# Stage tails by token halves, a new order of transposes behind each layer norm, and gated-delta steps moved by one hop

## The chip, the core and the metric

One core of one Trainium2 chip runs the whole program. The metric is the device time of one execution in microseconds; lower is better. Names: TensorE (PE, with PEld its weight loads), VectorE (DVE), ScalarE (ACT), GpSimd (POOL), SyncE (SP).

## What is computed

A trunk of two layers over 256 tokens of width 2048, in float32. Each layer is a mixer and an MLP, each followed by a layer norm of the scaled residual:

```python
for layer in range(DEPTH):                     # DEPTH = 2
    if layer % 2 == 0:                         # stick-breaking attention and RWKV7
        h = jnp.concatenate([o_sb, o_rw], axis=-1) @ ev_w_out[e]
    else:                                      # 32 heads, conv, chunked gated delta rule
        h = gated_deltanet(x @ od_w_in[o], ...) @ od_w_out[o]
    x = layer_norm(DN_ALPHA * x + h, ln1_g[layer], ln1_b[layer])
    x = layer_norm(DN_ALPHA * x + sq_relu_mlp(x, mlp_w1[layer], mlp_w2[layer]), ln2_g[layer], ln2_b[layer])
```

So there are four layer norms, numbered 0 to 3 in the code (the first to the last in the text). The gated delta rule solves a unit lower triangular system for every chunk of 64 tokens.

## The kernel before, in words

**Weights.** All products are made from a high and a low part of both operands: three matmuls (high x high, high x low, low x high) for one float32 product. The weights come in *units*: 256 rows by 384 or 512 columns, eight units to a panel. SyncE loads a unit into `raw` (L330), ScalarE casts it to the high part `wh` (L904, `split`), VectorE subtracts to get the low part `wl` (L1412, `split`), and TensorE uses both (`unit`, L392). `wh` and `wl` have four slots (RING), and a slot is free again when TensorE has counted `unit_used`. ScalarE and VectorE work LEAD = 2 units or more ahead.

**Modes of a unit.** In mode A (L425 to L431) the tokens are the stationary operand: for each of the two token halves (128 tokens each), six matmuls of 512 columns add to one PSUM bank of the half; a unit is 12 matmuls. Output projections and the second MLP matrix use it, so a panel's result is 128 x 1024 in two banks. In mode B (L419) and mode E (L411, first MLP matrix) the weights are stationary and the tokens move.

**Order of work.** Each engine runs a list written out by hand. `interleave` (L121, ScalarE and VectorE) and `drive` (L444, TensorE) mix a *mixer*, a generator that does one step of other work per hop, with the units. A tuple such as HOPS_MLP or HOPS1W says how many shares of the units belong to each hop. The queues are in order, so a wait in a mixer's step holds the units queued behind it. `interleave` also calls a `hook` when a panel's last unit is done: VectorE adds the panel to the residual `xres` (`add_residual`, L1466, which counts `evacuated` for the bank) and, in the last round of a stage, takes `bn_stats` of both token halves (L1478).

**The layer norm.** After the last panel of a stage `layer_norm(k)` aggregates the statistics of both token halves (L1490) on VectorE, and ScalarE makes 1/sqrt(var + eps) (L942, L944). `ln_tile` (L1494) then normalises one of eight tiles r of 128 tokens x 512 columns (column block c = r // 2, token half t = r % 2) with two operations (L1499, L1503), and counts `x_ready`. These tiles are turned by `new_x`: TensorE transposes the tile (`turn`, L476 and L483), ScalarE casts the result to the high part `aTh` (L931), and VectorE makes the low part (`low`, L1441), counting `xlo`. The next stage's units read these, k rows 512c to 512c + 511 from both token halves, that is tiles 2c and 2c + 1. `new_x` is the mixer of the next stage's first four hops, of two units each on TensorE. TensorE turns tiles 0 to 3 in hop 0, 4 and 5 in hop 1, 6 and 7 in hop 2, and at the end of hop y waits for 2y + 2 low parts (L491):

```python
for y, tiles in enumerate((range(0, 4), range(4, 6), range(6, 8), ())):
    for r in tiles:
        turn(r)
    pe.wait_ge(S("xlo"), 8 * k + 2 * y + 2)
    yield
```

After the last norm VectorE normalises the eight tiles, and SyncE stores each (L337 to L341).

**The end of a stage.** After the first mixer the last four units are the last unit of each of the four output panels (L691; VectorE's `out_hook`, L1756). Panel j uses bank pair 0 or 1, so its unit waits for the add of panel j - 2. After the second mixer the last eight units are two of each panel (L890, L2029). In an MLP each panel of the second matrix has its own bank pair and all its eight units in turn (`mlp`, L695 and L1764).

**The gated-delta groups.** `mix1` runs eight times, one a group of four value heads, beside 24 to 32 units (HOPS1W; the first hops have 1.5 units each, those of the levels half a unit). On VectorE: after the convolution a bound of the sigmoid's argument (L1887), an empty hop, then the scores masked and the values gated (L1892 to L1904, waits for `kq` of TensorE and `sig_v` of ScalarE), At (L1912), the first inverse and its block transpose (L1919 to L1926, counts `X1_ready`), then levels 1 to 6. On TensorE: scores (L757), decay logs (L766), transposes of the values (L774, waits for the masked scores), an empty hop, and the first level (`a_times_x`, L790), which waits for `X1_ready` (L795).

## Time and profile before

| | us |
|---|---|
| median of 3 runs (lowest to highest) | 2978.5 (2976.15 to 2980.04) |
| profiled execution, its own time | 2979.19 |
| its span | 2977.5 |
| PE busy / DVE busy / ACT busy | 2908.2 / 1843.6 / 1447.9 |
| mean granted clock of TensorE | 0.992 |
| start of the add at the end of the stage before norm 0, 1, 2, 3 | 563.3, 1284.7, 2238.1, 2960.3 |

The span is what the profiler saw of that execution; it lies 1.7 us inside the execution's own time. Busy time of PE is the sum of matmuls that overlap in the pipeline, so 98% says only that there is nearly always one in flight. The granted clock is 1 at TensorE's high level (2.4 GHz) and 0.5 at the low one (1.2 GHz).

### The profile page before, as it was taken

What the parts mean: (1) busy time and instruction counts of PE and PEld (TensorE: products, weight loads), DVE (VectorE), ACT (ScalarE), POOL (GpSimd) and SP (SyncE); (2) the same over time, 40 slices, a digit from 0 to 9 for tenths busy, and PEclk for the clock granted to TensorE, in tenths of its full rate; (3) what the DMA queues carried; (4) which work ended last, traced back from release to release, by engine and by line L of the source; (5) the groups of instructions that cost most, each with busy time, mean ns of one, the idle gap of its engine ahead of it and who ended that gap; (6) DMA issues with size and microseconds to landing.
All of it is one profiled execution on the core that took longest, in us unless ns stands there. A gap on an engine that the chain in (4) does not pass through costs nothing.

```text
span 2977.5 us, 53693 instructions
## 1 busy us (share of the span) xinstructions
PE 2908.2 (98%) x20900; PEld 2529.5 (85%) x20900; DVE 1843.6 (62%) x2535; ACT 1447.9 (49%) x2249; POOL 15.0 (1%) x31
## 2 busy tenths in 40 slices
PE   8999999899999999999999999999999999999997
PEld 8888897788888888889889987999877888888886
DVE  5777776755555555565667666566667555455565
ACT  5544544343443434435666664466654444344442
POOL 0000000000000000000000000000000000000000
PEclk9999999999999999999999999999999999999999
DMA  7433444565555556544344444534445555555553
GB/s 266 120 115 115 119 133 147 188 204 195 186 191 191 187 191 192 194 154 135 128 135 136 142 142 142 190 130 143 139 173 181 193 191 185 195 187 191 191 188 110
DMA packets 156765, 493.82 MB, mean 166 GB/s; under 512 B 15600, under 2 KB 50416, under 8 KB 155296
## 3 DMA queue, kind: packets, MB, share of 16 engines
q1 hardware_dynamic: 153488, 475.33, 49.2%
q0 software_dynamic: 2800, 14.94, 1.3%
q8 instruction: 149, 2.44, 0.4%
q10 hardware_dynamic: 288, 0.79, 0.1%
q14 instruction: 40, 0.33, 0.0%
HBM read 488.89 MB, written 2.10 MB: 165 GB/s over the span
## 4 chain that ended last, share of the span: by engine, by line
PE 89%; DVE 6%; ACT 3%; issue 1%; DMA 0%; DVEq 0%; ACTq 0%; SPq 0%
PE pp L430 43%; PE mp L430 12%; PE pp L414 8%; PE mp L414 8%; PE pp L416 4%; PE mp L416 4%; DVE wl L1412 1%; PE mp L836 1%; PE mp L790 1%; PE mp L805 1%; ACT wh L904 1%; PE mp L842 1%; PE mp L782 1%; DVE xres L1499 0%; PE mp L573 0%
## 5 line engine op out<-in xcount | busy, mean ns | idle before, releaser
L1412 DVE TENSOR_TENSOR wl<-raw,wh 128x1024 fp32r<-128x1024 f32 (+1 forms) x936 | 1101.7, 1184 | 825.2 <-ACT wh L904 824.3
L904 ACT CAST wh<-raw 128x1024 fp32r<-128x1024 f32 (+1 forms) x936 | 944.7, 1018 | 887.5 <-PE pp L430 295.6
L430 PE MATMUL pp<-aT,wh 128*128 128x256 f32 x3680 | 707.6, 292 | 11.6 <-DVE wl L1412 11.6
L430 PEld LDWEIGHTS pp<-aT,wh 128*128 128x128 f32 x3680 | 575.1, 192 | 30.1 <-issue 19.7
L430 PE MATMUL pp<-aT,wl 128*128 128x256 f32 x1840 | 521.5, 283 | 0.0
L414 PE MATMUL pp<-aT,wh 128*128 128x512 f32 x1024 | 364.1, 400 | 0.5 <-issue 0.4
L430 PE MATMUL pp<-wh,hTh 128*128 128x512 f32 x896 | 358.0, 400 | 2.9 <-DVE wl L1412 1.5
L414 PE MATMUL mp<-aT,wh 128*128 128x512 f32 x1024 | 359.1, 396 | 0.0
L430 PEld LDWEIGHTS pp<-aT,wl 128*128 128x128 f32 x1840 | 353.3, 192 | 0.0
L430 PE MATMUL pp<-wh,hTl 128*128 128x512 f32 x896 | 349.5, 390 | 0.0
L430 PE MATMUL pp<-wl,hTh 128*128 128x512 f32 x896 | 349.2, 390 | 0.0
L416 PE MATMUL pp<-aT,wl 128*128 128x256 f32 x1024 | 287.3, 281 | 0.0
L416 PE MATMUL mp<-aT,wl 128*128 128x256 f32 x1024 | 285.6, 279 | 0.0
L414 PEld LDWEIGHTS pp<-aT,wh 128*128 128x128 f32 x1024 | 194.2, 190 | 48.5 <-issue 2.1
L414 PEld LDWEIGHTS mp<-aT,wh 128*128 128x128 f32 x1024 | 192.2, 188 | 46.2
L430 PEld LDWEIGHTS pp<-wh,hTh 128*128 128x128 f32 x896 | 168.2, 188 | 40.9 <-DVE wl L1412 3.2
L430 PE MATMUL mp<-wh,hTh 128*128 128x512 f32 x512 | 199.2, 389 | 0.0
L430 PE MATMUL mp<-wl,hTh 128*128 128x512 f32 x512 | 199.2, 389 | 0.0
L430 PE MATMUL mp<-wh,hTl 128*128 128x512 f32 x512 | 199.2, 389 | 0.0
L430 PEld LDWEIGHTS pp<-wh,hTl 128*128 128x128 f32 x896 | 168.2, 188 | 35.9
L430 PEld LDWEIGHTS pp<-wl,hTh 128*128 128x128 f32 x896 | 168.4, 188 | 33.2 <-issue 0.5
L416 PEld LDWEIGHTS pp<-aT,wl 128*128 128x128 f32 x1024 | 194.9, 190 | 0.1
(307 smaller groups left out, 3051.0 us busy)
## 6 DMA issues: line engine op xcount, KB each, us to landing
raw<-in_w_dram SPq DMA_DIRECT2D x800, 512.0 KB, 3.4
raw<-in_w_dram SPq DMA_DIRECT2D x136, 384.0 KB, 3.5
ws<-in_ln_dram POOLq DMA_DIRECT2D x8, 1024.0 KB, 7.7
xres<-in_x_dram POOLq DMA_DIRECT2D x1, 2048.0 KB, 11.6
out_dram<-xres SPq DMA_DIRECT2D x8, 256.0 KB, 2.0
ws<-in_lora_dram POOLq DMA_DIRECT2D x8, 192.0 KB, 4.4
xres<-in_xt_dram POOLq DMA_DIRECT2D x2, 512.0 KB, 7.9
ws<-in_c_dram POOLq DMA_DIRECT2D x1, 576.0 KB, 7.2
```

Source lines behind the costliest of these rows:

```text
L414: mm(o, wh[:, slot, kk, c], aT[:, k, :, :].rearrange("p a b -> p (a b)"), start=first is not None and kk == 0, stop=False, skip_group_chec ...
L416: last = mm(o[:, 0:T], wl[:, slot, kk, c], ah[:, k, :], start=False, stop=end and kk == 1, skip_group_check=True)
L430: last = mm(o, lhs, rhs, start=opens and m == 0, stop=end and kk == 1 and m == 2, skip_group_check=True)
L782: last = nc.tensor.transpose(mb[2][:, h * P:(h + 1) * P], Xc[:, 2 * h:2 * h + 2, :].rearrange("p c t -> p (c t)"), ident)
L790: last = mm(mb[hf][half(c), h * P:h * P + 32], At[half(hf), c, h, half(hf)], Xp[:, :, 0, :], start=h == 0, stop=True, skip_group_check=True)
L805: last = mm(mb[2 + c][half(hf), h * P:h * P + 32], XTc[half(c), h, hf, :], Yn1[half(c), 4 * hf + h, :], start=h == 0, stop=True, skip_grou ...
L836: last = mm(bank[:, h * P:(h + 1) * P], lhs[:, h, :], rhs[:, h, :], start=h == 0, stop=True, skip_group_check=True)
L842: last = mm(bank[:, j * T:(j + 1) * T], lhs[:, j, :], rhs[:, 2 * j:2 * j + 2, :], start=j == 0, stop=True, skip_group_check=True)
L904: nc.scalar.copy(wh[:, q % RING, :, 0:width], raw[:, q, :, 0:width]).then_inc(S("hi_ready"), 1)
L1412: tt(wl[:, q % RING, :, 0:width], raw[:, q, :, 0:width], f(wh[:, q % RING, :, 0:width]), ALU.subtract).then_inc(S("lo_ready"), 1)
```

## The change

- **Tails by token halves.** A new function `tail` on TensorE works the last units of a stage in another order: the first token half of each unit, then the second half of each. It holds the last two units of the stage, in the last MLP the last four. After the first half it counts `tail`; `unit_used` is counted in the second half. VectorE's new `tail` adds, takes statistics and aggregates one token half at a time. After half 0 it normalises tile 0 at once (after the last norm's half all four tiles of the half). ScalarE's `layer_norm` becomes `norm_scale`, for one half.
- **Order of the turns.** TensorE turns tiles 2y and 2y + 1 in hop y, y = 0 to 3, and waits at the end of the hop for 2y + 2 low parts, as before. ScalarE's casts and VectorE's tiles and low parts follow: VectorE's hop 0 holds low 0, norm 1, norm 2, low 1; hop y after that norm 2y + 1, low 2y, low 2y + 1, norm 2y + 2.
- **Stores.** The eight output tiles are stored half by half.
- **Gated delta.** On VectorE the empty hop of `mix1` moves from behind L1887 to behind L1926, so the steps between run one hop earlier.
- **Start-up.** The semaphores `masks_in` and `c0_in` become one; both were waited for by both engines. In a short form of the kernel that stops after the first norm (stop == 1, not used here) the calls move likewise.

```diff
+TAILS = (0, 2, 3, 4)
...
             for r in range(8):
-                c, t = divmod(r, TT)
+                t, c = divmod(r, 4)
...
+            def tail(n, act, units):
...
+                ah, al = act
+                for t in range(TT):
+                    c = slice(t * P, (t + 1) * P)
+                    for u, buf, ks, first, opens, ends in units:
+                        if t == 0:
+                            if first is not None:
+                                pe.wait_ge(S("evacuated"), first)
+                            pe.wait_ge(S("lo_ready"), n * UNITS + (u + 1 + UNITS))
+                        o = ring[buf][:, t * WIDE:(t + 1) * WIDE]
+                        for kk, k in enumerate(ks):
+                            slot = u % RING
+                            for m, (lhs, rhs) in enumerate(((ah[:, k, c], wh[:, slot, kk, :]), (ah[:, k, c], wl[:, slot, kk, :]),
+                                                            (al[:, k, c], wh[:, slot, kk, :]))):
+                                last = mm(o, lhs, rhs, start=opens and kk == 0 and m == 0, stop=ends and kk == 1 and m == 2,
+                                          skip_group_check=True)
+                        if t:
+                            last.then_inc(S("unit_used"), 1)
+                        elif ends:
+                            last.then_inc(S("tail"), 1)
...
             def drive(one, units, u0=0, mixer=None, hops=()):
...
-                for y, tiles in enumerate((range(0, 4), range(4, 6), range(6, 8), ())):
-                    for r in tiles:
-                        turn(r)
+                for y in range(4):
+                    turn(2 * y)
+                    turn(2 * y + 1)
...
             pe.wait_ge(S("mix0_out"), GROUPS)
-            drive(blocks(P_OUT0, B_OUT0 + 4, "A", H, (0, 1, 0, 1), WIDE, per=1, u0=28, k0=14), 4, 28)
+            drive(blocks(P_OUT0, B_OUT0 + 4, "A", H, (0, 1, 0, 1), WIDE, per=1, u0=28, k0=14), 2, 28)
+            tail(P_OUT0, H, [(30, 0, (14, 15), B_OUT0 + 7, True, True), (31, 1, (14, 15), B_OUT0 + 8, True, True)])
             if stop == 1:
...
             def mlp(n0, b0, k):
-                def body(f, mixer=None):
+                def body(f, mixer=None, late=0):
                     n, b = f * 8 + n0, f * 8 + b0
                     drive(blocks(n, b, "E", A, (0, 1, 0, 1), WIDE), 4 * UNITS, 0, mixer, HOPS_MLP[:28])
-                    for u in range(4 * UNITS):
+                    for u in range(4 * UNITS - late):
                         j, q = divmod(u, UNITS)
...
+                    if late:
+                        tail(n, H, [(8 * UNITS - late + q, 3, (KT - 2 * late + 2 * q, KT - 2 * late + 2 * q + 1), None, False,
+                                     q == late - 1) for q in range(late)])
...
                 body(0, then(new_x(k), 24))
-                with pe.Fori(1, FG) as f:
+                with pe.Fori(1, FG - 1) as f:
                     body(f)
+                body(FG - 1, late=2 if k == 1 else 4)
...
             pe.wait_ge(S("mix1_out"), 16)
-            drive(blocks(P_OUT1B, B_OUT1B + 4, "A", H, (0, 1, 0, 1), WIDE, per=2, u0=24, k0=12), 8, 24)
+            drive(blocks(P_OUT1B, B_OUT1B + 4, "A", H, (0, 1, 0, 1), WIDE, per=2, u0=24, k0=12), 6, 24)
+            tail(P_OUT1B, H, [(30, 1, (12, 13), B_OUT1B + 8, True, False), (31, 1, (14, 15), None, False, True)])
             mlp(P_MLP1, B_MLP1, 3)
...
-                for tiles in (range(0, 4), range(4, 6), range(6, 8), ()):
+                for tiles in ((0, 1), (2, 3), (4, 5), (6, 7)):
                     for r in tiles:
                         c, t = divmod(r, TT)
+                        if r == 1:
+                            norm_scale(k - 1, 1)
                         if r < 7:
...
-                norm(0)
+                low(0)
                 norm(1)
-                for r in range(4):
-                    norm(r + 2)
+                norm(2)
+                low(1)
+                yield
+                for r in (2, 4, 6):
+                    norm(r + 1)
                     low(r)
-                yield
-                for r in range(4, 6):
-                    norm(r + 2)
-                    low(r)
-                if k in (1, 3):
...
-                    dve.wait_ge(S("x_ready"), 8 * k)
-                    dve.sem_inc(S("ws_free"), 1)
-                yield
-                low(6)
-                low(7)
-                yield
-                yield
+                    low(r + 1)
+                    if r < 6:
+                        norm(r + 2)
+                    elif k in (1, 3):
...
+                        dve.wait_ge(S("x_ready"), 8 * k)
+                        dve.sem_inc(S("ws_free"), 1)
+                    yield
...
+            def tail(k, n, b, panels):
...
+                dve.wait_ge(S("evacuated"), b + 2)
+                for t in range(TT):
+                    for x, (j, buf, u) in enumerate(panels):
+                        o, add = xres[:, t, j * WIDE:(j + 1) * WIDE], ring[buf][:, t * WIDE:(t + 1) * WIDE]
+                        if t == 0:
+                            dve.wait_ge(S("tail"), TAILS[k] + x + 1)
+                            st(tt(o, o, add, ALU.add))
+                            st.settle()
+                        else:
+                            used(n, u)
+                            tt(o, o, add, ALU.add).then_inc(S("evacuated"), 1)
+                            dve.wait_ge(S("evacuated"), b + x + 3)
+                        st(nc.vector.bn_stats(stats[:, t, j, :], o))
+                    st.settle()
+                    nc.vector.bn_aggr(mv[:, t, :], stats[:, t, :, :].rearrange("p c s -> p (c s)")).then_inc(S("ln_var"), 1)
+                    dve.wait_ge(S("ln_in"), 32 * (k + 1))
+                    dve.wait_ge(S("ln_var"), TT * k + t + 1)
+                    if t == 0 and k < 3 and stop != 1:
+                        ln_tile(k, 0)
+                    elif k == 3 or stop == 1:
+                        for c in range(4):
+                            ln_tile(k, TT * c + t)
...
-            def out_hook(n, b, bufs, per, u0, scale, stat):
+            def out_hook(n, b, bufs, per, u0, scale, stat, panels=4):
...
                         add_residual(b + j, j, bufs[j], scale, stat)
-                return [per * j + per - 1 for j in range(4)], hook
+                return [per * j + per - 1 for j in range(panels)], hook
...
             st.leave_straight()
-            interleave(None, (), 4, wide(P_OUT0), *out_hook(P_OUT0, B_OUT0 + 4, (0, 1, 0, 1), 1, 28, False, True), stop != 1,
+            interleave(None, (), 4, wide(P_OUT0), *out_hook(P_OUT0, B_OUT0 + 4, (0, 1, 0, 1), 1, 28, False, True, 2), stop != 1,
                        begun=True, u0=28)
-            layer_norm(0)
+            tail(0, P_OUT0, B_OUT0 + 6, [(2, 0, 30), (3, 1, 31)])
             if stop == 1:
-                for r in range(8):
-                    ln_tile(0, r)
                 return
...
                             add_residual(f_ * 8 + (b0 + j), j - 4, j - 4, mixer is not None, last)
-                    interleave(mixer, HOPS_MLP, 8 * UNITS, wide(n), [UNITS * j + UNITS - 1 for j in range(8)], hook, ahead,
-                               begun=True, wait=2)
+                    interleave(mixer, HOPS_MLP, 8 * UNITS, wide(n), [UNITS * j + UNITS - 1 for j in range(8 - last)], hook,
+                               ahead, begun=True, wait=2)
                 body(0, True, False, then(new_x(2 * k + 1), 56))
...
                 body(FG - 1, k == 0, True)
+                tail(2 * k + 1, (FG - 1) * 8 + n0, (FG - 1) * 8 + (b0 + 7), [(3, 3, 8 * UNITS - 1)])
             mlp(P_MLP0, B_MLP0, 0)
-            layer_norm(1)
             st.leave_straight()
...
                 bounded(E1[:, 4:8, :], qkv[:, 4:8, :])
-                yield
                 yield
...
                                     Q0.rearrange("p a t -> p (a t)")).then_inc(S("X1_ready"), 1)
+                yield
                 yield
...
             dve.sem_inc(S("ws_free"), 1)
-            interleave(None, (), 8, wide(P_OUT1B), *out_hook(P_OUT1B, B_OUT1B + 4, (0, 1, 0, 1), 2, 24, False, True), True, begun=True, u0=24)
-            layer_norm(2)
+            interleave(None, (), 8, wide(P_OUT1B), *out_hook(P_OUT1B, B_OUT1B + 4, (0, 1, 0, 1), 2, 24, False, True, 3), True, begun=True, u0=24)
+            tail(2, P_OUT1B, B_OUT1B + 7, [(3, 1, 31)])
             mlp(P_MLP1, B_MLP1, 1)
-            layer_norm(3)
-            for r in range(8):
-                ln_tile(3, r)
```

## Rows read from the trace of the kernel before

**Rows 1.** The page: engines' busy time; DMA issues (count, KB each, median us to landing).

```profile
PE 2908.2 (98%) x20900; PEld 2529.5 (85%) x20900; DVE 1843.6 (62%) x2535; ACT 1447.9 (49%) x2249; POOL 15.0 (1%) x31
...
ws<-in_ln_dram POOLq DMA_DIRECT2D x8, 1024.0 KB, 7.7
```

**Rows 2.** Waits of TensorE over the span (us in total, times, longest us).

```profile
PE mp L483 <- DVE xres L1503: 19.8, 12, 5.2
...
PE mp L790 <- DVE ws L1926: 7.5, 8, 1.2
```

**Rows 3.** Timeline at the second norm (start us, us, engine line op, [idle before]).

```profile
1281.52 0.39 PE L430 MATMUL mp<-wh,hTl 128*128 128x512 f32 x1
...
1284.67 1.22 DVE L1474 TENSOR_TENSOR xres<-xres,mp 128x1024 f32<-128x1024 f32 x1 [3.08 <-PE mp L430]
...
1289.34 1.11 PE L483 MATMUL mp<-cc,xres 128*128 128x128 f32 x4 [4.71 <-DVE xres L1503]
...
1295.05 0.78 PE L430 MATMUL pp<-aT,wh 128*128 128x256 f32 x2
```

**Rows 4.** Timeline of the second and third pair of turns behind the first norm.

```profile
581.83 0.47 PE L414 MATMUL pp<-aT,wh 128*128 128x512 f32 x1
...
587.46 1.04 PE L483 MATMUL mp<-cc,xres 128*128 128x128 f32 x8
...
588.25 0.47 PE L414 MATMUL pp<-aT,wh 128*128 128x512 f32 x1
...
588.71 1.29 DVE L1441 TENSOR_TENSOR aT<-mp,aT 128x512 fp32r<-128x512 f32 x2 [1.42 <-ACT aT L931]
```

**Rows 5.** Timeline at the first norm.

```profile
559.67 1.29 DVE L1478 BATCH_NORM_STATS2 ws<-xres 128x6 f32<-128x512 f32 x2
...
567.96 1.11 PE L483 MATMUL mp<-cc,xres 128*128 128x128 f32 x4 [5.24 <-DVE xres L1503]
...
573.67 0.78 PE L414 MATMUL pp<-aT,wh 128*128 128x512 f32 x1
```

**Rows 6.** Timeline at the third norm.

```profile
2236.14 1.29 DVE L1478 BATCH_NORM_STATS2 ws<-xres 128x6 f32<-128x512 f32 x2
...
2248.43 0.78 PE L414 MATMUL pp<-aT,wh 128*128 128x512 f32 x1
```

**Rows 7.** Timeline of VectorE at the last norm.

```profile
2960.33 1.22 DVE L1474 TENSOR_TENSOR xres<-xres,mp 128x1024 f32<-128x1024 f32 x1 [8.52 <-PE mp L430]
...
2963.40 0.75 DVE L1499 SCALAR_TENSOR_TENSOR xres<-xres,small,ws 128x512 f32<-128x512 f32 x1
...
2974.34 0.75 DVE L1503 SCALAR_TENSOR_TENSOR xres<-xres,small,ws 128x512 f32<-128x512 f32 x1
```

**Rows 8.** Timeline of one gated-delta group (g=1), from the scores to the first level.

```profile
1493.39 1.22 DVE L1412 TENSOR_TENSOR wl<-raw,wh 128x1024 fp32r<-128x1024 f32 x1 [3.36 <-ACT wh L904]
...
1495.44 1.06 ACT L1215 ACTIVATE ws<-ws 128x1024 f32<-128x1024 f32 x1
...
1509.77 0.28 PE L430 MATMUL pp<-aT,wl 128*128 128x256 f32 x1
...
1510.94 0.67 PE L790 MATMUL mp<-ws 64*64 64x32 f32 x32 [0.89 <-DVE ws L1926]
```

**Rows 9.** Windows (PE, PEld, DVE, ACT, POOL busy; granted clock; DMA share, GB/s); timeline.

```profile
576.00:580.00 4.00, 4.00 (x21) 3.41 (x21) 3.96 (x6) 0.54 (x1) 0.00 (x0) 0.82 0.02 3
1296.00:1300.00 4.00, 4.00 (x30) 4.00 (x29) 3.96 (x7) 1.92 (x3) 0.00 (x0) 0.80 0.00 0
2250.00:2254.00 4.00, 4.00 (x16) 3.42 (x15) 3.96 (x6) 1.29 (x2) 0.00 (x0) 0.58 0.00 0
...
575.10 0.63 PE L414 MATMUL pp<-aT,wh 128*128 128x512 f32 x1
...
575.74 0.63 PE L414 MATMUL pp<-aT,wh 128*128 128x512 f32 x1
```

More of the change, by code:

```diff
@@ L937, in used, with norm_scale @@
                 act.wait_ge(S("unit_used"), n * UNITS + (u + 1 + RING))
-            def layer_norm(k):
-                for t in range(TT):
-                    act.wait_ge(S("ln_var"), TT * k + t + 1)
-                    st(go(rstd[:, t:t + 1], mv[:, t, 1:2], ACT.Ln, bias=eps_ln))
-                    st.settle()
-                    go(rstd[:, t:t + 1], rstd[:, t:t + 1], ACT.Exp, scale=-0.5).then_inc(S("ln_rstd"), 1)
+            def norm_scale(k, t):
+                act.wait_ge(S("ln_var"), TT * k + t + 1)
+                st(go(rstd[:, t:t + 1], mv[:, t, 1:2], ACT.Ln, bias=eps_ln))
+                st.settle()
+                go(rstd[:, t:t + 1], rstd[:, t:t + 1], ACT.Exp, scale=-0.5).then_inc(S("ln_rstd"), 1)
             for n in (1, 2):
@@ L1162, in _ @@
             mlp(P_MLP0, B_MLP0, 0)
-            layer_norm(1)
+            norm_scale(1, 0)
             st.leave_straight()
@@ L1391, in _ @@
             interleave(None, (), 8, wide(P_OUT1B), (), nothing, True, begun=True, u0=24)
-            layer_norm(2)
+            norm_scale(2, 0)
             mlp(P_MLP1, B_MLP1, 1)
-            layer_norm(3)
+            norm_scale(3, 0)
+            norm_scale(3, 1)
         @block.vector
@@ L1485, in sigmoid_tail @@
                 st.settle()
-            def layer_norm(k):
-                st.settle()
-                for t in range(TT):
-                    nc.vector.bn_aggr(mv[:, t, :], stats[:, t, :, :].rearrange("p c s -> p (c s)")).then_inc(S("ln_var"), 1)
-                dve.wait_ge(S("ln_in"), 32 * (k + 1))
-                dve.wait_ge(S("ln_var"), TT * (k + 1))
             def ln_tile(k, r):
```

14 lines of the change are left out of this document (6 added, 8 removed).

## The prediction

> **What bounds the kernel.** I read the page first [rows 1]: TensorE is busy for 98% of the 2977.5 us, so a change pays only where it takes away time in which TensorE stands still, works at the low clock, or is done while the end still waits. The list of TensorE's waits [rows 2] names the two places that the change touches. The first is the turn of the normalised rows (L483), which waited 19.8 us for VectorE in 12 waits (4 at each of the three layer norms that a stage follows). The second is L790, the first level of the gated-delta solve, 7.5 us in 8 waits (one a group). A third is not in that list, since no matmul follows it: the last layer norm and its stores. The timelines of these four places [rows 3, 5, 6, 7], of one gated-delta group [rows 8] and of the clock [rows 9] carry the sum. The profiled execution took 2979.19 us around its span; the median of the runs shown is 2978.5, 0.7 us lower.
>
> **Tail by token halves, middle norm (after the first MLP).** Now the sums of the first token half are complete one unit's time earlier: the 12th matmul from the end starts at 1281.52 and ends at 1281.91, while TensorE ends at 1284.63 (1289.34 less its wait of 4.71) [rows 3]. From the end of the sums to the first turn VectorE and ScalarE took those 4.71 us. Of these, the add (1.22) and the two statistics (1.29 [rows 5]) are halved and one of two aggregations goes: 3.4 us are left. The first turn then starts at 1285.3, not 1289.34. But the second turn comes later after the first than now: add, statistics, aggregation of half 1, the low part of turn 0 and the norm of tile 1 stand between, 0.7 + 0.7 + 0.4 + 0.6 + 1.5, about 3.9 us. From there, transposes and hand-over 1.1, cast 0.6 and low part 0.7 make 2.5. The first unit of the next stage, which needs turns 0 and 1 alone, starts 6.4 us after the first turn, at 1291.7. Before, it was 1295.05 [rows 3]: **-3.4 us**.
>
> **First norm (after the first mixer).** VectorE is the late one there: it is still at statistics until 560.9 [rows 5]. Two half panels follow (1.3 each), then aggregation and one tile (1.9): first turn at 565.6 instead of 567.96. Two more half panels delay the second turn by 1.3 over the case above, so the first unit starts 7.7 us later, at 573.2 against 573.67: **-0.4 us**. TensorE's own tail gets 1.3 us longer, since unit 31's first half waits for the bank ahead of unit 30's second half; that ends at about 564, ahead of the turn, and costs nothing. The norm's weights are 7.7 us on the way in the median [rows 1] and are asked for ahead of the last four units, of 2.7 us each.
>
> **Third norm (after the second mixer).** VectorE is free of the third panel at 2237.4 [rows 6]; 3.4 us more give the first turn at 2240.7, and another 6.4 the first unit at 2247.1 instead of 2248.43: **-1.4 us**.
>
> **The new order of the turns.** In the kernel before, four turns came in hop 0, two in hop 1, two in hop 2, and the wait at the end of each hop was for low parts of the hop before: it never held TensorE. Now hop y turns tiles 2y and 2y+1 and waits at once for their own low parts, since the hop's units read them. What that takes is measured: two turns start at 587.46, matmuls go on at 588.25 (0.79), and the two low parts are done at 588.71 + 1.29 = 590.00 [rows 4]. That is 2.54 after the start, with 0.05 to restart 2.6, where 0.8 was paid. So each of hops 1, 2 and 3 stands 1.8 us: nine times, **+16.2 us**. VectorE has normalised the tiles by then (two units take 5.63 [rows 4]; in a hop of 8.2 it has two low parts, two norms of a tile and two splits, 7.8 us in all), with 0.3 to spare, so nothing is added by it. And the pair that was turned in the shadow of the wait at the start is now turned in the open: 3 x 0.8, **+2.4 us**.
>
> **The last norm.** Four units are halved, so half 0 is complete two units' time, 5.4 us, before TensorE's end at 2960.29, at 2954.9. Before, VectorE started there with the add at 2960.33, the first tile at 2963.40, and was done at 2974.34 + 0.75 = 2975.1, eight tiles of 1.46 us [rows 7]. Now: first tile 1.8 after 2954.9, four tiles until 2962.5, half 1's add, statistics and aggregation 1.8, four tiles until 2970.2. **-4.9 us**; the stores behind them run as before. ScalarE splits the last unit's weights one unit time ahead of its first half, and waits for nothing new.
>
> **The gated-delta steps.** The steps from the masked scores to the first inverse run one hop earlier, and the pause stands ahead of the levels. Before, TensorE's last matmul ahead of L790 started at 1509.77, the next could have at 1509.89, and L790 started at 1510.94: 1.05 us lost, of which the wait names 0.89 [rows 8]. Eight groups give 7.5 named [rows 2] and 1.3 of restarts; in the last group 0.6 at L774 goes too. The masked scores now start right behind the split that ends at 1494.6, and the operation after them needs ScalarE's last exponential, done at 1496.5 [rows 8]; weight splits behind it come out 1.0 us later than before. TensorE uses them over 2 us after that, so the cover holds; if it failed, 1 us a group would be lost. The inverse is then ready about 2 us before TensorE asks. **-9.4 us**, between 0 and 9.4.
>
> **The clock.** TensorE's granted clock falls to the low level (1.2 GHz) while it waits at a norm and comes back in the first units after: a mean of 0.82 over 576 to 580 is 1.4 us at 0.5, so it rose at about 577.4; in the same way at 1297.6 and 2253.4. A pair of matmuls takes 0.64 us at the low level [rows 9] and 5.63/16 = 0.35 at the high one [rows 4]. The low stretches after the first unit's start were thus 3.8, 2.6 and 4.9 us at the three norms. Now the turns are further apart, and the first unit follows an idle stretch; I give each 1 us more of the low level at nearly half speed, **+1 us**, bounds -1 and +4 (the low stretches as long again would cost 5).
>
> The two merged start-up semaphores change no order: both engines waited for both loads before. 0.
>
> **Sum:** -3.4 - 0.4 - 1.4 + 16.2 + 2.4 - 4.9 - 9.4 + 1 = +0.1 on 2979.19. Against the median 2978.5 the same sum gives 2978.6; I take 2979.0, between them. That is no change: about 0.2%, 6 us, is what a measurement of this kernel can tell. The form of the result is what I am surest of: large terms of both signs that cancel. Chance **0.68**, its own range 2973 to 2985.
>
> **Rivals.** (a) *The stalls trip the clock* (slower). TensorE stands 1.8 us in each 8, three times in a row, right after its clock came back. For it: the clock fell at every norm's wait of about 5 us. Against: it stayed at full in all shorter waits, the 0.89 at L790 [rows 8] among them. A fall costs up to 10 us at the low level, 4.6 us; one at each norm makes +14, **2993**. It decides from two falls on. Chance 0.08. The Trainium skill (TensorE: Matmul & The Clock Gate, "A second HAM failure mode: psum-queue depth-cycling") has it that frequent short idling between groups of matmuls can make the clock go up and down; by that rule it would be 2993, by the rows 2979, and no row here shows such a fall.
> (b) *The earlier gated-delta steps stop VectorE ahead of the splits* (slower). At hop 4 VectorE now waits for TensorE's scores and ScalarE's sigmoid while two units' splits are queued behind. If TensorE catches up with the splits, the 9.4 is taken back: **2988**. For it: the splits do come later. Against: over 2 us of slack. Chance 0.08.
> (c) *The hop waits are cheaper than measured* (faster): ScalarE and VectorE stand ready, so turn, cast and low part could run closer. Without the nine stalls it would be **2963**. Against: the 2.54 us were measured with both idle ahead of it. Chance 0.06.
> (d) *The starts find the clock still up* (faster): the turns now fall into the wait and break it. No low stretch after the first units would save the 11.3 us of it at 0.45 (1 - 0.35/0.64), 5.1, and the 1 us that I added, and three second turns at the full clock come 0.35 sooner (0.8 to the cast, not 1.1): 7.1 less, **2972**. Against: the clock fell with turns in the wait before, too. Chance 0.10.
>
> Range: 2971.5 to 2987, which takes in (d) and the forecast with its bounds and stops short of (b). Faster by over 0.2%: (c), (d), 0.16. Within: 0.68. Slower: (a), (b), 0.16.
>
> **What would show it.** In the list of waits: L414 and L430 waiting for the low part (L1441's line) nine times for about 1.8 us, L790 without a wait. In the timeline: the first turn 2 to 4 us after TensorE's end at the first two norms, the first unit 6 to 8 us after the first turn; the last tile some 10 us after TensorE's end instead of 15. I am wrong if the nine waits are absent, if L790 still waits, or if the granted clock shows a second fall behind a norm.

## The result and the profile after

The changed kernel took 2983.3 us (median of 20 runs, 2980.5 to 2985.4), the kernel before 2979.7 on the same chip (20 runs, 2975.1 to 2984.5): ratio 1.0015, 95% interval 1.0008 to 1.0021. That is 3.5 us more, where the prediction's sum was +0.1; it is inside the 0.2% that it called no change, but on its slow side. The time itself is 4.3 us above the forecast of 2979.0. Of all executions in this document one, of the kernel with the turns between the units (below), ran at a mean granted clock of 0.669 and took 3974.7 us; it does not count in the ratio there. The two profiled executions differ by 4.65 us (2979.19 and 2983.84; spans 2977.5 and 2982.2).

The page of the changed kernel, against [rows 1]: TensorE's busy time is the same to about 0.1%, norm weights no later.

```profile
PE 2911.4 (98%) x20900; PEld 2531.0 (85%) x20900; DVE 1845.5 (62%) x2540; ACT 1449.2 (49%) x2249; POOL 15.0 (1%) x31
...
ws<-in_ln_dram POOLq DMA_DIRECT2D x8, 1024.0 KB, 7.4
```

TensorE's waits (us in total, times, longest us), against [rows 2]. The turn is now L508, VectorE's low part L1475, the mode E matmuls L416 and L418, those of mode A and the narrow units L432 and L462, the first level L820.

```profile
PE mp L508 <- DVE xres L1528: 14.4, 5, 4.5
PE pp L432 <- DVE wl L1446: 13.5, 7, 9.6
PE pp L416 <- DVE aT L1475: 12.2, 8, 1.6
PE pp L432 <- DVE aT L1475: 6.1, 4, 1.6
PE pp L462 <- DVE xres L1506: 2.8, 2, 1.9
```

The two lines of L1475 are the new waits: twelve, of which three are the starts of a stage and nine the hops. L820 is not in the list, where L790 stood with 7.5 us. Here is one hop whole, in the timeline (start us, us, engine line op, idle before), against [rows 4]:

```profile
589.58 1.03 PE L508 MATMUL mp<-cc,xres 128*128 128x128 f32 x8
590.22 1.07 ACT L964 CAST aT<-mp 128x512 fp32r<-128x512 f32 x2 [5.39 <-PE mp L508]
590.84 1.29 DVE L1475 TENSOR_TENSOR aT<-mp,aT 128x512 fp32r<-128x512 f32 x2 [1.90 <-ACT aT L964]
...
592.18 0.50 PE L416 MATMUL pp<-aT,wh 128*128 128x512 f32 x1 [1.56 <-DVE aT L1475]
```

Two turns, two casts and two low parts: 2.60 us from 589.58 to 592.18. All nine pairs took 2.59 to 2.60.

The first norm, against [rows 5]: the turns are 5.2 us apart, and the first unit starts where it did.

```profile
560.06 0.50 PE L462 MATMUL pp<-wh,hTh 128*128 128x512 f32 x1 [1.92 <-DVE xres L1506]
565.95 0.66 PE L508 MATMUL mp<-cc,xres 128*128 128x128 f32 x4
571.12 1.12 PE L508 MATMUL mp<-cc,xres 128*128 128x128 f32 x4 [4.51 <-DVE xres L1528]
573.64 0.79 PE L416 MATMUL pp<-aT,wh 128*128 128x512 f32 x1 [1.40 <-DVE aT L1475]
```

The second norm, against [rows 3] (add of half 0, the two turns, the first unit), and the third, against [rows 6]:

```profile
1289.75 0.69 DVE L1540 TENSOR_TENSOR xres<-xres,mp 128x512 f32<-128x512 f32 x1 [0.42 <-PE mp L462]
...
1293.17 0.66 PE L508 MATMUL mp<-cc,xres 128*128 128x128 f32 x4 [0.81 <-DVE xres L1528]
1297.02 0.66 PE L508 MATMUL mp<-cc,xres 128*128 128x128 f32 x4 [3.19 <-DVE xres L1528]
1299.08 0.80 PE L432 MATMUL pp<-aT,wh 128*128 128x256 f32 x2 [1.40 <-DVE aT L1475]
...
2242.83 0.66 PE L508 MATMUL mp<-cc,xres 128*128 128x128 f32 x4 [2.73 <-DVE xres L1528]
...
2249.20 0.79 PE L416 MATMUL pp<-aT,wh 128*128 128x512 f32 x1 [1.40 <-DVE aT L1475]
```

The last norm, against [rows 7]: VectorE starts with half 0 (2964.41) while TensorE still works at half 1 (its last matmul 2969.36 + 0.39), and the last tile starts at 2979.00, done 10.0 us after TensorE instead of 14.8.

```profile
2964.41 0.69 DVE L1540 TENSOR_TENSOR xres<-xres,mp 128x512 f32<-128x512 f32 x1 [3.14 <-PE mp L462]
...
2969.36 0.39 PE L462 MATMUL mp<-wh,hTl 128*128 128x512 f32 x1
...
2979.00 0.75 DVE L1528 SCALAR_TENSOR_TENSOR xres<-xres,small,ws 128x512 f32<-128x512 f32 x1
```

A gated-delta group (g=1), against [rows 8]: VectorE's transpose that makes the first inverse is done at 1517.66, and the level starts at 1519.76, right behind the matmuls.

```profile
1516.95 0.71 DVE L1974 STREAM_TRANSPOSE ws<-ws 128x512 f32<-128x512 f32 x1
...
1519.55 0.28 PE L432 MATMUL pp<-aT,wl 128*128 128x256 f32 x1
1519.76 0.67 PE L820 MATMUL mp<-ws 64*64 64x32 f32 x32
```

The windows (busy time of PE, PEld, DVE, ACT, POOL; granted clock; DMA share, GB/s), against [rows 9]: the second, fourth and fifth fall in the time after the first units of the three norms, the third is the hop shown above, at full clock. The first is new and is taken up below.

```profile
560.00:564.00 4.00, 3.94 (x11) 3.10 (x12) 3.86 (x8) 0.00 (x0) 0.00 (x0) 0.60 0.96 394
576.00:580.00 4.00, 4.00 (x19) 3.45 (x19) 1.61 (x3) 0.00 (x0) 0.00 (x0) 0.77 0.79 253
589.00:593.00 4.00, 2.44 (x18) 2.02 (x17) 2.13 (x4) 2.78 (x4) 0.00 (x0) 1.00 0.51 149
1304.00:1308.00 4.00, 4.00 (x32) 4.00 (x32) 0.00 (x0) 0.00 (x0) 0.00 (x0) 0.89 0.24 94
2252.00:2256.00 4.00, 4.00 (x20) 3.43 (x20) 1.17 (x2) 0.00 (x0) 0.00 (x0) 0.77 0.81 261
```

**By stretches.** The same event in both traces gives the offset of the changed kernel; the difference of two offsets is what a stretch gained or lost. The predicted column adds the prediction's terms that fall in the stretch, the clock's +1 spread over the three norms. The changed kernel came to the first norm 0.37 us late (the statistics that start at 556.09 before start at 556.46), ahead of everything that the change touches there, so the first stretch is -0.4 of the norm's own and +0.4 from ahead of it.

| stretch, up to | before | after | stretch | predicted |
|---|---|---|---|---|
| first unit after norm 0 | 573.67 | 573.64 | -0.03 | -0.4 |
| last hidden panel of the first MLP | 1199.88 | 1207.62 | +7.77 | +6.5 |
| first unit after norm 1 | 1295.05 | 1299.08 | -3.71 | -3.4 |
| first level of group 0 | 1417.51 | 1427.30 | +5.76 | +5.4 |
| first level of group 7 | 2159.03 | 2161.06 | -7.76 | -8.2 |
| first unit after norm 2 | 2248.43 | 2249.20 | -1.26 | -1.4 |
| last hidden panel of the second MLP | 2875.54 | 2885.00 | +8.69 | +6.5 |
| end of the last tile | 2975.09 | 2979.75 | -4.80 | -4.9 |
| sum | | | +4.66 | +0.1 |

Six of the eight are within 0.5 us. The two MLPs lost 1.3 and 2.2 us more than forecast, and that is most of what is left over.

**Where that is.** A panel of eight mode E units has two paces. These are starts of VectorE's add that ends a panel, in the changed kernel (first and third block of hidden panels of the first MLP) and in the kernel before (first and second block):

```profile
608.77 1.22 DVE L1821 TENSOR_TENSOR ws<-ws,pp 128x1024 f32<-128x1024 f32 x1
...
631.38 1.22 DVE L1821 TENSOR_TENSOR ws<-ws,mp 128x1024 f32<-128x1024 f32 x1
...
963.49 1.21 DVE L1821 TENSOR_TENSOR ws<-ws,pp 128x1024 f32<-128x1024 f32 x1
...
985.68 1.22 DVE L1821 TENSOR_TENSOR ws<-ws,mp 128x1024 f32<-128x1024 f32 x1
```

```profile
601.90 1.21 DVE L1772 TENSOR_TENSOR ws<-ws,pp 128x1024 f32<-128x1024 f32 x1
...
624.09 1.21 DVE L1772 TENSOR_TENSOR ws<-ws,mp 128x1024 f32<-128x1024 f32 x1
...
778.08 1.22 DVE L1772 TENSOR_TENSOR ws<-ws,pp 128x1024 f32<-128x1024 f32 x1
...
800.69 1.21 DVE L1772 TENSOR_TENSOR ws<-ws,mp 128x1024 f32<-128x1024 f32 x1
```

The distance is 22.61 or 22.19 us, in both kernels, with no wait of TensorE and a granted clock of 1.00. It stays the same between all four adds of a block. Before, the four blocks of each MLP were short, long, long, short; after, long, long, short, long and four times long. What this cost can be read off the first blocks. From the first unit to the add of the last hidden panel they took 94.79 and 95.38 us before, 102.97 and 103.20 after: 8.2 and 7.8 more. Hops and turns are 6.2 of each (three pairs at 2.60, less two at 0.79), and 1.7 is four panels of 0.42 at the long pace. The other six blocks added 0.5 in all: one more of them was long. (From the last add of a block to that of the next took 177.4 to 177.9 us at the long pace and 175.9 to 176.6 at the short one, 1.4 between the means, with some tenths of a spread.) So the paces are some 4 of the 4.66 us. Whether they belong to the change or to that execution needed runs.

### The profile page after: what moved, and what is told of

It is laid out like the page before. It is cut to its first block, busy times and chain, and to the rows that moved or that the text cites. A ratio compares the mean times of both kernels' runs of the same rounds, so it can differ in the third digit from the quotient of the medians.

```text
span 2982.2 us, 53566 instructions
## 1 busy us (share of the span) xinstructions
PE 2911.4 (98%) x20900; PEld 2531.0 (85%) x20900; DVE 1845.5 (62%) x2540; ACT 1449.2 (49%) x2249; POOL 15.0 (1%) x31
## 4 chain that ended last, share of the span: by engine, by line
PE 91%; DVE 5%; ACT 2%; issue 1%; DMA 0%; DVEq 0%; ACTq 0%; SPq 0%
PE pp L432 45%; PE mp L432 11%; PE pp L416 8%; PE mp L416 8%; PE pp L418 4%; PE mp L418 4%; PE mp L866 1%; DVE wl L1446 1%; PE mp L835 1%; PE mp L820 1%; PE mp L872 1%; PE mp L812 1%; DVE aT L1475 1%; PE mp L787 0%; PE mp L796 0%
## 5 line engine op out<-in xcount | busy, mean ns | idle before, releaser
L432 PE MATMUL pp<-aT,wh 128*128 128x256 f32 x3680 | 708.0, 292 | 18.0 <-DVE wl L1446 11.9
L432 PEld LDWEIGHTS pp<-aT,wh 128*128 128x128 f32 x3680 | 575.3, 192 | 37.7 <-issue 19.8
L432 PE MATMUL pp<-aT,wl 128*128 128x256 f32 x1840 | 521.5, 283 | 0.0
L416 PE MATMUL pp<-aT,wh 128*128 128x512 f32 x1024 | 366.7, 402 | 12.2 <-DVE aT L1475 12.2
L416 PE MATMUL mp<-aT,wh 128*128 128x512 f32 x1024 | 361.7, 398 | 0.0
L432 PEld LDWEIGHTS pp<-aT,wl 128*128 128x128 f32 x1840 | 353.4, 192 | 0.0
L432 PE MATMUL pp<-wh,hTh 128*128 128x512 f32 x880 | 351.5, 399 | 1.5 <-DVE wl L1446 1.5
L432 PE MATMUL pp<-wh,hTl 128*128 128x512 f32 x880 | 343.3, 390 | 0.0
L432 PE MATMUL pp<-wl,hTh 128*128 128x512 f32 x880 | 343.0, 390 | 0.0
L418 PE MATMUL pp<-aT,wl 128*128 128x256 f32 x1024 | 288.8, 282 | 0.0
L418 PE MATMUL mp<-aT,wl 128*128 128x256 f32 x1024 | 287.1, 280 | 0.0
L416 PEld LDWEIGHTS pp<-aT,wh 128*128 128x128 f32 x1024 | 194.3, 190 | 62.5 <-DVE aT L1475 14.4
L416 PEld LDWEIGHTS mp<-aT,wh 128*128 128x128 f32 x1024 | 192.4, 188 | 47.6
L432 PEld LDWEIGHTS pp<-wh,hTh 128*128 128x128 f32 x880 | 165.2, 188 | 38.2 <-DVE wl L1446 3.2
L418 PEld LDWEIGHTS pp<-aT,wl 128*128 128x128 f32 x1024 | 195.2, 191 | 0.2
L432 PEld LDWEIGHTS pp<-wh,hTl 128*128 128x128 f32 x880 | 165.2, 188 | 35.2
L418 PEld LDWEIGHTS mp<-aT,wl 128*128 128x128 f32 x1024 | 193.3, 189 | 0.0
L432 PEld LDWEIGHTS pp<-wl,hTh 128*128 128x128 f32 x880 | 165.3, 188 | 32.5 <-issue 0.5
L432 PE MATMUL mp<-wh,hTh 128*128 128x512 f32 x488 | 189.8, 389 | 0.0
L432 PE MATMUL mp<-wl,hTh 128*128 128x512 f32 x488 | 189.8, 389 | 0.0
```

The costliest lines, as they stand in the source:

```text
L416: mm(o, wh[:, slot, kk, c], aT[:, k, :, :].rearrange("p a b -> p (a b)"), start=first is not None and kk == 0, stop=False, skip_group_chec ...
L418: last = mm(o[:, 0:T], wl[:, slot, kk, c], ah[:, k, :], start=False, stop=end and kk == 1, skip_group_check=True)
L432: last = mm(o, lhs, rhs, start=opens and m == 0, stop=end and kk == 1 and m == 2, skip_group_check=True)
```

## The experiments

All edits are to the kernel before or after, shown as short diffs. Times are medians, with the ratio to the kernel before on the same chip.

### The gated-delta step alone

Kernel before, with only the empty hop moved from ahead of the masked scores to behind the first inverse:

```diff
                 bounded(E1[:, 4:8, :], qkv[:, 4:8, :])
                 yield
-                yield
...
                                     Q0.rearrange("p a t -> p (a t)")).then_inc(S("X1_ready"), 1)
                 yield
+                yield
```

> The kernel before with one edit: the empty hop of the gated-delta mixer moved behind the first inverse. Theory (the step lands in slack): the wait at L790 goes in all eight groups, each group's period falls by 1.0 us as in the changed kernel, nothing new waits: 8 us less than before. Rival (VectorE stopped ahead of the weight splits takes part of it back): 0 to 4 us less, with new waits of TensorE for the low weight part in the groups.

2970.25 us, ratio 0.997 (0.9958 to 0.9982): -9.1, where 8 was expected. The wait of L790 is gone from the list. The term of -9.4 holds, and rival (b), that VectorE would fall behind with the splits, falls.

### The changed kernel with the old order of the turns

```diff
-                for y in range(4):
-                    turn(2 * y)
-                    turn(2 * y + 1)
+                for y, tiles in enumerate((range(0, 4), range(4, 6), range(6, 8), ())):
+                    for r in tiles:
+                        turn(r)
```

and the same order on ScalarE and VectorE.

> The changed kernel with the old order of the turns (four, two, two, none) on all three engines; tails by halves and the moved gated-delta hop kept. Theory (nine waits of 1.6 to 1.8 us and three pairs of turns in the open cost 18 us): the nine waits for low parts go, first units start within 1 us of the changed kernel's at the first and third norm, and the time is 14 to 15 us less than before, 18 less than the changed kernel. Rival (the loss against my sum is in TensorE's pace or in its clock, and the turn order costs little): within 4 us of the changed kernel.

2967.24 us, ratio 0.9959 (0.9947 to 0.9972): -12.1, and 16.0 less than the changed kernel; 14 to 15 and 18 were expected. By the medians the tails add 3 us of gain to the gated-delta step. Not one wait of a matmul for the low part is in its list. The first unit behind norm 0 starts at 574.84, 1.2 us later than in the changed kernel.

### The new order of the turns alone

Kernel before, with the order of the changed kernel on the three engines (the diff above reversed, on the kernel before).

> The kernel before with the new order of the turns alone. Theory: nine waits of TensorE for the low parts, 1.6 us each by the list, three pairs of turns in the open, and starts 0.7 us later as the first low part waits for its turn: 20 us more than before (18 to 22). Rival (the early first turn hides them or the waits replace others): 0 to 8 us more.

3001.81 us, ratio 1.0074 (1.0061 to 1.0087): +22.5. Its waits:

```profile
PE mp L483 <- DVE xres L1502: 23.2, 6, 5.2
...
PE pp L414 <- DVE aT L1441: 12.2, 8, 1.6
...
PE pp L430 <- DVE aT L1441: 6.1, 4, 1.6
```

The same twelve waits for low parts as in the changed kernel. The median is just above the 18 to 22 that were expected. Without halved tails the first unit behind norm 0 starts at 574.88, 1.2 us later than before (0.45 of it from ahead of the norm); by the traces all three norms start 0.7 to 0.8 later. So the price of the order is 18.6 in hops and turns, 2.3 in these late starts and the rest in long panels (seven of eight blocks). Together with the runs above, the three parts do not simply add: -9.1 and +22.5 make +13.4, the change came to +3.5, so by the medians the tails are worth 9.9 us with the new order and 3.0 with the old one. These medians hold paces too. The three starts and the last tile alone, read in the traces as above, changed by -12.5 through the tails with the new order and by -6.3 with the old one. So with the new order the tails give some 6 us more. The new order is what lets the first unit start before tile 3 is normalised; it pays far more than that for it.

### The turns between the units

The changed kernel, with each pair turned by TensorE between the two units of the hop before, so that casts and low parts run beside a unit:

```diff
+                turn(0)
+                turn(1)
                 for y in range(4):
-                    turn(2 * y)
-                    turn(2 * y + 1)
                     pe.wait_ge(S("xlo"), 8 * k + 2 * y + 2)
                     yield
+                    if y < 3:
+                        turn(2 * y + 2)
+                        turn(2 * y + 3)
+                    yield
```

and one unit a step in TensorE's hops there.

> The changed kernel with TensorE's turns moved half a hop ahead: the pair for the next two units is turned between the two units of this hop, and only the low parts are waited for at the hop's end. Theory: a unit of 2.8 us hides the 1.8 us of cast and low part, the nine waits go, VectorE's 7.8 us a hop against TensorE's 6.4 leave at most 1 us at a hop: 13 to 16 us less than the changed kernel, 10 to 12 less than before. Rival (VectorE is the bound of these hops, so the wait only moves): 0 to 6 us less than the changed kernel, with waits for low parts or for the tiles' norm in hops 2 and 3.

2969.68 us, ratio 0.997 (0.9959 to 0.9982): -9.7, or 13.6 less than the changed kernel. Of the waits for low parts only the starts are left, but TensorE's turns wait more often for VectorE's norms (L1530), 11 times instead of 5:

```profile
PE mp L508 <- DVE xres L1530: 18.3, 11, 4.5
PE pp L416 <- DVE aT L1477: 2.8, 2, 1.4
```

```profile
586.08 0.66 PE L508 MATMUL mp<-cc,xres 128*128 128x128 f32 x4 [0.75 <-DVE xres L1530]
```

VectorE's and ScalarE's order is that of the changed kernel, so the place of TensorE's turns decides the waits for low parts. The six new waits, of 0.59 to 0.75 us, are 4.1 in all: to that extent the rival, that the wait only moves, came true. The nine waits (16.2 by the forecast) and two first blocks at the short pace (3.4), less these six with their restarts, are about the 13.6.

### One hop wait

The kernel with the old order of the turns (2967.24 us), with the last pair turned a hop later, where its units read it:

```diff
-                for y, tiles in enumerate((range(0, 4), range(4, 6), range(6, 8), ())):
+                for y, tiles in enumerate((range(0, 4), range(4, 6), (), range(6, 8))):
```

> The kernel with the tails and the gated-delta step of the change but the old order of the turns (2967.24 us), except that the last pair of tiles is turned one hop later, in the hop whose units read it, so that TensorE waits once a norm for its own low parts. The term of the sum: 3 waits of 1.6 to 1.8 us, the two turns themselves were in the open before too: +5. Theory 'a hop wait sets the slow pace of the units behind it' (periods of a panel of 22.6 us instead of 22.2 in the first block of hidden panels of both MLPs): both first blocks slow, +3.4 more, 2975 to 2976 in all. Rival 'the pace has nothing to do with the waits': first blocks at 22.2, 2972.

2971.17 us, ratio 0.9975 (0.9966 to 0.9985); the profiled span is 2972.2, against 2965.2 of the kernel that it was made from. The three waits are there (in mode E twice, in the narrow units once):

```profile
PE pp L416 <- DVE aT L1475: 3.1, 2, 1.6
...
PE pp L432 <- DVE aT L1475: 1.6, 1, 1.6
```

Both first blocks ran at 22.61 us a panel, as the first theory said, and so did all the other six. In the first MLP the trace shows the pace change at the wait. The rows are L416's 128x512 matmuls ahead of it and behind it (duration in ns, minimum, median, maximum; first and last start; the 501 is the one that starts behind the wait), with the wait between:

```profile
L416 PE MATMUL pp<-aT,wh x19: 392/395/395, 584.9 to 591.2; 128*128 128x512 f32 x19
```

```profile
596.90 0.50 PE L416 MATMUL pp<-aT,wh 128*128 128x512 f32 x1 [1.56 <-DVE aT L1475]
```

```profile
L416 PE MATMUL pp<-aT,wh x16: 395/398/501, 596.9 to 602.3; 128*128 128x512 f32 x16
```

In the second MLP the matmuls were at the long pace before the wait already (from 2252.8, behind a pair of turns; the wait ends at 2266.4), so there it set nothing. The profiled execution was the slowest of ten (2973.87; the fastest 2967.93), so it doesn't tell how the first blocks ran in the median one. The median, 2971.2, is nearer to the rival's 2972 than to the first theory's 2975; it was measured on another chip than the 2967.24, and by ratios the difference is 0.0016, 4.8 us, with both intervals 0.001 either way, so the time alone does not tell them apart.

### Both kernels once more

No edit; a second profiled execution of each.

> The changed kernel once more, for the pace of its eight blocks of hidden panels (first profile: slow, slow, fast, slow in the first MLP, four times slow in the second). Theory 'the pace is set by the program': the same pattern of 22.6 and 22.2 us a panel. Rival 'it is drawn anew in each execution': another pattern, and a span that differs by 1.7 us for each block that changes.

> The kernel before once more, for the same question (first profile: fast, slow, slow, fast in both MLPs). By the program: the same. Drawn anew: another pattern, span 2977.5 plus or minus 1.7 us for each block that changes.

Spans 2984.1 and 2975.6. After: all eight blocks long. Before: short, long, short, short, then long, long, short, short. The patterns differ from those of the first executions, so the pace is not fixed by the program alone: it differs by execution, or by chip (on which one the first profiles were taken is not known). The spans moved with the counts: one more long block and +1.9 us, one fewer and -1.9. But the draw is not even. Over all profiled executions, by the same reading of VectorE's adds:

| | first block of an MLP long | all blocks long |
|---|---|---|
| with hop waits (changed kernel twice, new order alone, one hop wait, tail by units) | 10 of 10 | 36 of 40 |
| without (kernel before twice, gated-delta step, old order, turns between units, best version) | 1 of 12 | 27 of 48 |

The second block was long in all 22 MLPs. Chips do not explain the first column: the four kernels profiled on one chip give 2 of 2 with hop waits (new order alone) and 0 of 6 without.

The starts of the matmuls inside the first panels show where the pace is set. Once the clock is back it never changes between two interruptions by turns; at an interruption it can change either way. Behind a pair of turns with a wait for low parts (a gap of 2.95 us between two 512-column matmuls) in the first blocks of the 22 MLPs it was long in 22 of 26 cases, behind a pair without any wait (a gap of 1.14) in 4 of 22. With the new order alone, in the second MLP, the four stretches behind norm 2 were short, long, short, long. So a hop wait makes the long pace likely and not certain, and what counts for the block is the stretch behind the last turns.

### The first norm's tail by units

In the tail behind norm 0, unit 31 waits for the bank (1.92 us, the first line at 560.06 above) ahead of unit 30's second half. The edit works that tail unit by unit; VectorE's order stays:

```diff
-                for t in range(TT):
-                    c = slice(t * P, (t + 1) * P)
-                    for u, buf, ks, first, opens, ends in units:
+                steps = [(t, x) for x in units for t in range(TT)] if n == P_OUT0 else [(t, x) for t in range(TT) for x in units]
+                if True:
+                    for t, (u, buf, ks, first, opens, ends) in steps:
+                        c = slice(t * P, (t + 1) * P)
```

> The changed kernel with the tail of the first norm alone worked unit by unit (unit 30 half 0, half 1, then unit 31 half 0, half 1), so that unit 31 reaches its bank 1.35 us later. Theory 'the wait of 1.92 us for the bank trips the clock': the wait is 0.6 us, the low stretch of 3.4 us at 561 is gone, the first turn comes 0.6 to 1.3 us earlier, but the low stretch behind the first units may be 10.2 us again in place of 6.8, so that the whole stays within 1.5 us of the changed kernel (2983.3). Rival 'the fall comes from the norm, not from this wait': low stretches as in the changed kernel.

2982.89 us, ratio 1.0016 (1.0006 to 1.0026). The wait of 1.92 us and the low clock behind it are gone; waits of 0.87 and 0.56 are left, as in the kernel before. From its list of waits, and its window:

```profile
PE pp L463 <- DVE xres L1507: 1.4, 2, 0.9
```

```profile
560.00:564.00 4.00, 2.57 (x12) 1.77 (x10) 3.79 (x8) 0.22 (x1) 0.00 (x0) 1.00 0.95 387
```

The first unit starts at 573.13, 0.5 us earlier than in the changed kernel, but that is no gain of the edit: the whole trace is 0.5 us ahead when it comes to the norm. From the statistics of the panel before last to the first unit it is 17.17 us here and 17.18 in the changed kernel:

```profile
555.96 1.29 DVE L1511 BATCH_NORM_STATS2 ws<-xres 128x6 f32<-128x512 f32 x2
...
573.13 0.79 PE L416 MATMUL pp<-aT,wh 128*128 128x512 f32 x1 [1.40 <-DVE aT L1476]
```

```profile
556.46 1.29 DVE L1510 BATCH_NORM_STATS2 ws<-xres 128x6 f32<-128x512 f32 x2
```

VectorE is the late one at this norm, so what TensorE does sooner there comes to nothing; the expected 0.6 to 1.3 us at the first turn did not come. The low clock came in one piece of 10.2 us (566.9 to 577.1) instead of two of 3.4 and 6.8, as the expectation held possible, and ended 4.0 us into the first units, against 4.2. As forecast the whole moves by less than can be measured.

### The best version

The old order of the turns and the tail by units together.

> The best candidate: the changed kernel with the old order of the turns (2967.24 us by itself) and with the tail of the first norm worked unit by unit, which took 0.5 us off the start of the first unit there. If the two add up: about 2966.5, no wait of 1.92 us for the bank and no low clock at 561; the first block of hidden panels of both MLPs at the fast pace of 22.2 us, since no hop wait stands ahead of it (rival: the pace of the first block has nothing to do with the hop waits, then it may be slow). Nothing beyond 1 us can be gained over 2967.24 if the tail's order matters only there.

2963.56 us (5 runs, 2963.0 to 2964.7), ratio 0.9951 (0.9937 to 0.9964): 15 us, 0.5%, below the kernel before and 20 below the changed one. Expected was 2966.5, with nothing beyond 1 us to gain over 2967.24; it is 3.7 less than that. None of it is shown to be the tail by units. At the end of the first block the trace is 0.7 us ahead of the old order's (668.78 and 669.50), but 0.56 of that it brings along to the norm (its statistics start at 555.94, not 556.50), and from there to the first unit both take 18.33. Of the rest, 1.7 is in the other blocks of the first MLP (two long ones, not three), 0.5 between norm 1 and the first gated-delta level, where this execution had no low clock near 1384, and 0.8 in the second MLP. The two were measured on different chips, and their ratios' intervals overlap. So the old order alone is as good a candidate. Both first blocks were short.

## Why the prediction was right, and where it was off

**The form was right**: large terms of both signs that cancel. The runs with one part each gave them: the gated-delta step -9.1 (predicted -9.4), the new order +22.5 (predicted +16.2 and +2.4), the tails -3.0 or -9.9, by the order (predicted -10.1, with the new one). That the time falls into the range is owed in part to the range's width of 15 us: the difference came to +3.5 for +0.1, and what makes it up is no term of the sum.

**The starts** came at -0.4, -3.7 and -1.3 us, each from the offset ahead of it, for -0.4, -3.4 and -1.4. The first turn came 0.35 us later than forecast at norm 0 (565.95, not 565.6; the prediction's own terms, 560.9 + 2.6 + 1.9, make 565.4), and 0.37 is what the trace brought along to the norm. The way from it to the first unit was 7.7 as forecast; at norms 1 and 2 that way was 5.9 and 6.4, for 6.4.

**The hop waits** were sized right: 2.60 us a pair, from [rows 4], nine times. Rival (c), that they run closer, falls: turn, cast and low part have no gap to give. VectorE's work in a hop was put at 7.8 us; the trace has 6.4 (583.82 to 592.18). The conclusion, that it adds nothing, stood.

**The last norm**: last tile 4.8 us nearer to TensorE's end, for 4.9. This was the step with the longest chain of small numbers, and each of its durations stood in a row.

**The clock's term** was +1. After the first units' starts the low clock lasted 4.2, 5.8 and 4.6 us (by the windows above until 577.8, 1304.9 and 2253.8), for 3.8, 2.6 and 4.9 before: 3.3 us more at 0.45 is +1.5. Norm 1 alone carries it: there the clock fell at 1298.1, behind the second turn, where before it fell at 1287.4, in the wait. That is also why the way from first turn to first unit is 0.5 shorter there: the second pair of steps ran at full clock, 2.06 us from turn to unit (1297.02 to 1299.08) for 2.5. So of rival (d) a small part came true, at one norm, and was paid back in the units; the low clock was there behind every start.

**Rival (a) fell, but an argument against it was wrong.** The nine hop waits of 1.56 us, and the 30 in the other kernels that have them, were followed by no low clock. But "it stayed at full in all shorter waits" is not so. The kernel before has a wait of 2.14 us for a weight split at 1382.36, and the granted clock was 0.87 and 0.70 in the windows 1380 to 1384 and 1384 to 1388; I had looked at L790 and at the norms only.

```profile
1382.36 0.50 PE L430 MATMUL pp<-aT,wh 128*128 128x256 f32 x2 [2.14 <-DVE wl L1412]
```

```profile
1384.00:1388.00 4.00, 4.00 (x26) 4.00 (x26) 4.00 (x8) 3.94 (x7) 0.00 (x0) 0.70 0.59 184
```

And the new bank wait of 1.92 us was followed by 0.60 in 560 to 564. The prediction put the longer tail there at 1.3 us that "costs nothing". That held, though the clock fell in it: with and without this wait the way through the norm is the same 17.2 us, as the tail by units shows. The Trainium skill (TensorE: Matmul & The Clock Gate, "A second HAM failure mode: psum-queue depth-cycling") says that small idle times between groups of matmuls can throttle the clock again and again. By the traces a fall can come behind a wait of some 2 us, while waits of 1.56 us, three in a row with two units between them, brought none.

**What failed is a step that the prediction did not have**: that a unit of mode E takes the same time before and after. It took "two units take 5.63" from [rows 4] as a property of the unit. A unit's time has two values, and with hop waits the first block of hidden panels always had the larger (10 of 10, against 1 of 12 without). Two blocks at 1.7 us are 3.4 us, about what the medians rose by (3.5) over a sum of 0.1; in the profiled execution the paces are 4 of the 4.66. That the hop waits raise the chance of the long pace rests on removal (turns between the units, old order) and on the counts behind single interruptions (22 of 26 against 4 of 22). The wait that was added back alone is clear in one MLP of its one trace and says nothing in the other, and its median did not show the 3.4. By what means is open: the wait ends, the same matmuls follow, and each takes 395 to 403 ns instead of 392 to 395. A shorter wait need not do it: with the turns between the units the gaps were 2.1 us, with 0.6 to 0.75 of waiting in them, and the short pace followed in 4 of 4. Whether the later blocks depend on it too is not settled by these counts.

## What to carry to other kernels

Where a consumer's transposes need a cast and a second pass before they can be read, issue them a step ahead of the units that read them: turned at the point of use, each pair cost 2.6 us instead of 0.8, nine times, and ate two good edits. Test the parts of a change alone before judging the whole; here one part was worth -9, one +22, and the third some 6 us more with the second than without. A unit time read from one stretch of a trace should be read in several before it is multiplied. And before a start that is 0.5 us earlier is called the gain of an edit, take the offset ahead of the edited place from it.

## What was unexpected of the hardware

**Two paces of the same matmuls at full clock.** The rows are L416's 128x512 matmuls in the changed kernel, in a long block (620 to 670) and in the short one (980 to 1030); columns are duration in ns (minimum, median, maximum), first and last start, and shapes.

```profile
L416 PE MATMUL pp<-aT,wh x64: 395/398/403, 628.9 to 651.2; 128*128 128x512 f32 x64
```

```profile
L416 PE MATMUL pp<-aT,wh x64: 392/394/395, 983.3 to 1005.1; 128*128 128x512 f32 x64
```

A pair of a 512-column and a 256-column matmul comes every 0.353 or every 0.347 us (22.61 or 22.19 over 64), all through a block of four panels, and the next block can have the other. In the first block of an MLP it can change at every pair of turns, both ways. Such draws may be a part of why executions of one program differ (the kernel before: 9 us between its lowest and highest); that was not shown.

**The clock can fall behind a wait of about 2 us.** The bank wait of 1.92 us at 560 (one of 0.87 us ends 3.6 us ahead of it) was followed by the low clock in all five profiled executions that had it (a mean of 0.58 to 0.71 over 560 to 564), and in none of the six without it. The wait of 2.1 us for a split near 1384 to 1396 was followed by one in four of eleven executions. So length alone does not decide; what does is open.
